# The first block's input projections as three fp32r products on split rows, with the norm factor applied at eviction

**Profile.** The page is one execution under the profiler, slowest core; times in us unless marked ns, Lnnn a source line. Parts: engine busy times, 40 slices in busy tenths (PEclk is TensorE's granted clock), DMA queues, the critical chain, the costliest instruction groups (busy, mean ns, idle before and its releaser), DMA issues.

```text
span 1264.8 us, 18014 instructions
## 1 busy us (share of the span) xinstructions
PE 1164.9 (92%) x7552; PEld 878.4 (69%) x7552; DVE 461.7 (37%) x945; ACT 396.5 (31%) x766; POOL 29.5 (2%) x46
## 2 busy tenths in 40 slices
PE   8999999999989999999999899877799998998775
PEld 7999999777568999999877745333278685443221
DVE  5665554530643665644363311000034612110001
ACT  5433334231462443444254311011024713110001
POOL 0000000200010000000200000000020000000000
PEclk9999999999989999999999899888799898998887
DMA  9755443632103555454474489999988536999996
GB/s 366 285 180 185 167 167 134 249 128 81 67 2 125 213 196 180 187 189 146 169 306 168 191 353 422 422 422 421 423 356 316 233 110 279 421 422 421 423 423 260
DMA packets 45910, 322.67 MB, mean 255 GB/s; under 512 B 5384, under 2 KB 5640, under 8 KB 7808
## 3 DMA queue, kind: packets, MB, share of 16 engines
q1 hardware_dynamic: 44304, 314.71, 63.2%
q0 software_dynamic: 688, 3.69, 0.8%
q10 hardware_dynamic: 832, 3.05, 0.7%
HBM read 320.36 MB, written 3.16 MB: 256 GB/s over the span
## 4 chain that ended last, share of the span: by engine, by line
PE 76%; DMA 17%; DVE 4%; issue 1%; ACT 1%; SPq 1%; ACTq 0%; DVEq 0%
PE bank L1113 10%; PE bank L1111 10%; PE bank L1112 10%; DMA arena<-in_stream 9%; DMA sm<-in_stream 9%; PE bank L1154 8%; PE bank L1121 7%; PE bank L1584 5%; PE bank L1563 3%; PE bank L1165 3%; PE bank L1603 3%; PE bank L1199 2%; PE bank L1175 2%; PE bank L1619 2%; PE bank L1294 1%
## 5 line engine op out<-in xcount | busy, mean ns | idle before, releaser
L1111 PE MATMUL bank<-r_hi,w_hi 128*128 128x272 f32 (+1 forms) x928 | 265.8, 286 | 0.0
L1113 PE MATMUL bank<-r_hi,w_lo 128*128 128x272 f32 (+1 forms) x928 | 265.3, 286 | 0.0
L1112 PE MATMUL bank<-r_lo,w_hi 128*128 128x272 f32 (+1 forms) x928 | 264.8, 285 | 0.0
L1716 DVE TENSOR_TENSOR w_lo<-ring,w_hi 128x2048 fp32r<-128x2048 f32 x65 | 148.9, 2292 | 117.8 <-ACT w_hi L750 117.8
L750 ACT ACTIVATE w_hi<-ring 128x2048 fp32r<-128x2048 f32 x65 | 124.5, 1917 | 207.0 <-PE bank L1113 207.0
L1111 PEld LDWEIGHTS bank<-r_hi,w_hi 128*128 128x128 f32 x928 | 175.9, 190 | 0.2
L1113 PEld LDWEIGHTS bank<-r_hi,w_lo 128*128 128x128 f32 x928 | 175.8, 189 | 0.0
L1112 PEld LDWEIGHTS bank<-r_lo,w_hi 128*128 128x128 f32 x928 | 175.4, 189 | 0.1
L1154 PE MATMUL bank<-xn,ring 128*128 128x256 f32 (+1 forms) x432 | 98.3, 385 | 0.0
L2102 DVE TENSOR_TENSOR arena<-arena,bank 128x256 f32<-128x256 f32 x16 | 6.7, 421 | 237.6 <-ACT arena L1007 237.6
L1154 PEld LDWEIGHTS bank<-xn,ring 128*128 128x128 f32 x432 | 81.3, 190 | 14.6 <-ACT sq L890 1.2
(11 more groups left out here) (328 smaller groups left out, 1498.6 us busy)
## 6 DMA issues: line engine op xcount, KB each, us to landing
ring<-in_stream SPq DMA_DIRECT2D x153, 1024.0 KB, 5.0
arena<-in_stream SPq DMA_DIRECT2D x74, 1024.0 KB, 26.3
sm<-in_stream SPq DMA_DIRECT2D x18, 1024.0 KB, 26.1
G<-in_stream SPq DMA_DIRECT2D x10, 1024.0 KB, 24.6
w_ukv<-in_stream SPq DMA_DIRECT2D x10, 1024.0 KB, 25.3
sq<-in_stream SPq DMA_DIRECT2D x10, 1024.0 KB, 26.1
xn<-in_stream SPq DMA_DIRECT2D x10, 1024.0 KB, 26.6
mixT<-in_stream SPq DMA_DIRECT2D x8, 1024.0 KB, 26.2
```

What stands on the lines that cost most here:

```text
L1111: mm(dst, w_high, x_high, start=first, stop=False)
L1112: mm(dst, w_high, x_low, start=False, stop=False)
L1113: return mm(dst, w_low, x_high, start=False, stop=last)
L1716: V.tensor_tensor(w_lo[:, q % 2, :], chunk((A_FFN1, A_FFN2)[f] + q), w_hi[:, q % 2, :].bitcast(F32), ALU.subtract).then_inc(S("w_lo_ready" ...
```

**Old kernel.**

| | before |
|---|---|
| device time, median of 3 (lowest to highest) | 1268.64 us (1268.47 to 1269.49) |
| profiled execution: time / span | 1266.63 us / 1264.8 us |
| PE busy | 1164.9 us, 92% |
| DVE busy | 461.7 us, 37% |
| ACT busy | 396.5 us, 31% |
| granted TensorE clock, mean | 0.953 |
| chain of waits, share by engine | PE 76%, DMA 17%, DVE 4% |
| low part of a weight chunk (L1716, DVE, 128x2048) | 2292 ns each |
| high part of a weight chunk (L750, ACT, 128x2048) | 1917 ns each |

**Task.**

```python
h = h + 0.5 * swiglu(rmsnorm(h, ffn1_norm), ffn1_w_gate, ffn1_w_up, ffn1_w_down)   # 272 rows: 16 meta tokens + 256
u = rmsnorm(h, mix_norm) @ w_in
qa, ka, va, qb, ckv, iq, ik, iw = split(u)
...
o_a = diff_attention(qa, ka, va, lam, bias_a, ...)       # 4 heads, two score maps each
q_lat = rmsnorm(einsum('blhd,hdc->blhc', qb, b_w_uk))
dots = einsum('bqhd,bkd->bqhk', iq, ik)                  # 8 index heads: the score that top_k selects by
score = einsum('bqh,bqhk->bqk', iw, relu(dots))
_, sel = top_k(score, 64)
o_b = attention of q_lat over the selected rows of c     # 4 heads
h = h + concat([o_a, o_b]) @ w_out
h = h + 0.5 * swiglu(rmsnorm(h, ffn2_norm), ffn2_w_gate, ffn2_w_up, ffn2_w_down)
```

**Modification.**

- The projections of the first block use `split_mm`: high and low fp32r parts of the rows (gain applied, norm factor not) and of each weight chunk. ScalarE writes the high parts, VectorE the low parts; the low part of a chunk overwrites the chunk in its slot, and the high parts take a piece of the arena and ring slots 4 and 5, so that the stream has four slots for these twelve chunks. The third chunk is split in its first 128 columns only.
- `xn` of this norm is gone. VectorE reads every unit's bank and multiplies the norm factor in (ScalarE did the copy before for units 4 and up); ScalarE squares what was written. The value units get the factor as a per-token scale on ScalarE, from a few small matmuls that turn it.
- The index dots use banks 4 to 7 in turn instead of 4 and 5, and the order of score adds, top-k rounds, splits and scalings on VectorE is interleaved by hand.
- The last 16 tokens' values are one 512-column product in three fp32r matmuls per k, in place of two 256-column fp32 matmuls per k.
- The first two chunks of the output product are issued ahead of the last attention units' turns.

```diff
-        ring = sb("ring", [P, NS, CH])
+        def both(name, shape):
+
+            space = nc.sbuf_tensor(name, shape, F32)
+            plain = space.__enter__()
+            space.__exit__(None, None, None)
+            return plain, sb(name + "_r", shape, F32R)
+
+        ring, ring_r = both("ring", [P, NS, CH])
         hT = sb("hT", [P, KT, T1])
-        xn = sb("xn", [P, KT, T1])
+        xn, hg_lo = both("xn", [P, KT, T1])
...
+            FR = 4 * CH + 2 * (KT + 4) * T1
+            QZ = AR - CH - 8 * T2
+            fr("below_rows", [P, QZ - KT * T1 - FR])
+            hg_hi = fr("hg_hi", [P, KT, T1])
+            fr("at_queries", [P, 8 * T2])
+            in_hi = [fr("in_hi", [P, CH])[:, :], ring_r[:, 4, :], ring_r[:, 5, :]]
 
...
@@ order of the ring's slots @@
-        turn = 0
+        turn, around = 0, list(range(NS))
         for n in range(NCHUNK):
             l = next((l for l in range(LAYERS) if MOE_AT[l] <= n < MOE_AT[l] + QUADS * QCH), None)
+            if n == A_IN1:
+                turn, around = 0, [3, 0, 1, 2]
+            if n == A_OUT1:
+                turn, around = 0, [3, 0, 1, 2, 4, 5]
+                last[4] = last[5] = ("proj_ready", U1)
             if l is None:
-                j = turn % NS
+                j = around[turn % len(around)]
                 turn += 1
             else:
-                j = moe_slots(slot_of[A_IN2[l]])[(n - MOE_AT[l]) % NS2]
-                turn = 0
+                if n == MOE_AT[l]:
+                    turn, around = 0, slot_of[A_IN2[l]:A_IN2[l] + NS]
+                j = moe_slots(around)[(n - MOE_AT[l]) % NS2]
...
@@ ScalarE @@
+            def in_high(d):
+                act.wait_ge(S("residual_ready"), d + 1)
+                copy(hg_hi[:, d, :], hT[:, d, :], ACT.Copy, scale=gain(G_NORM + KT + d)).then_inc(S("x_hi_ready"), 1)
+
+            def split_in(p):
+                w, hi = in_views(p)
+                loaded(act, A_IN1 + p)
+                in_part_free(act, p)
+                copy(hi, up_view(A_IN1 + p)[:, :, 0:in_cols(p)], ACT.Copy).then_inc(S("w_hi_ready"), 1)
+
+            def square_unit(u, dst, src):
+                first_saved(act, u)
+                copy(dst, src, ACT.Square).then_inc(S("square_saved"), 1)
 
...
             ffn(0)
+            split_in(0)
+            split_in(1)
+            split_in(2)
+            for d in range(KT):
+                in_high(d)
             squares(1)
+            split_in(3)
+            token_root(1)
+            split_in(4)
...
-            save(4, lambda: copy(iwT[0:8, :], bank[0][64:72, NMETA:T1], ACT.Copy, scale=IH ** -0.5),
-                 lambda: copy(ikT[0:64, :], bank[0][0:64, 0:T1], ACT.Copy),
-                 lambda: copy(ikT[64:128, :], bank[0][0:64, 0:T1], ACT.Copy))
+                copy(ql_sq[:, t, 0:T2], bank[4 + t % 2][:, 0:T2], ACT.Square).then_inc(S("square_saved"), 1)
+
             for t in range(2):
-                save(5 + 2 * t, lambda: copy(uT[:, 12 + t, :], bank[1 + 2 * t][:, 0:T1], ACT.Copy),
-                     lambda: copy(sq[:, 8 + t, :], bank[1 + 2 * t][:, 0:T1], ACT.Square))
-                if t == 0:
-                    save(6, lambda: copy(iw[:, 0:2, :], bank[2][:, 0:16].rearrange("p (t n) -> p t n", t=2), ACT.Copy))
-                for h in range(4):
-                    relu(4 * t + h)
-            for t in range(4):
-                save(8 + t, lambda: copy(uT[:, 8 + t, NMETA:T1], bank[t][:, 0:T2], ACT.Copy))
-                if t >= 2:
-                    for h in range(4):
-                        relu(4 * t + h)
+                square_unit(5 + t, sq[:, 8 + t, :], uT[:, 12 + t, :])
+            save(7, lambda: copy(iw[:, 0:2, :], bank[3][:, 0:16].rearrange("p (t n) -> p t n", t=2), ACT.Copy))
+            for h in range(4):
+                relu(h)
+            split_in(5)
+            for h in range(4):
+                relu(4 + h)
+            split_in(6)
+            for h in range(4):
+                relu(8 + h)
+            split_in(7)
+            for h in range(4):
+                relu(12 + h)
             act.wait_ge(S("bias_moved"), 16)
             act.dma_start(row_mat, row_consts).then_inc(S("rows_loaded"), 16)
             for t in range(4):
-                save(12 + t, lambda: copy(uT[:, t, NMETA:T1], bank[t][:, 0:T2], ACT.Copy),
-                     lambda: copy(sq[:, t, 0:T2], bank[t][:, 0:T2], ACT.Square))
+                square_unit(12 + t, sq[:, t, 0:T2], uT[:, t, NMETA:T1])
                 for j in range(2):
                     save_latent(2 * t + j)
+                if t in (0, 2):
+                    split_in(8 + t // 2)
             for t in range(4):
-                save(16 + t, lambda: copy(uT[:, 4 + t, :], bank[t][:, 0:T1], ACT.Copy),
-                     lambda: copy(sq[:, 4 + t, :], bank[t][:, 0:T1], ACT.Square))
-            save(20, lambda: copy(va[:, 0, 0:256], bank[0][:, 0:256], ACT.Copy))
+                square_unit(16 + t, sq[:, 4 + t, :], uT[:, 4 + t, :])
+                if t in (0, 2):
+                    split_in(10 + t // 2)
+
+            def value_copy(dst, src, t):
+                return copy(dst, src, ACT.Copy, scale=lamb[:, 5 + t:6 + t])
+
+            first_saved(act, 5)
+            save(20, lambda: value_copy(va[:, 0, 0:256], bank[0][:, 0:256], 0))
             take_root(bank[7][0:64, 0:T1], G_EPSH, "head_sums", 1)
-            save(21, lambda: copy(va[:, 1, 0:256], bank[1][:, 0:256], ACT.Copy))
-            save(22, lambda: copy(va[:, 0, 256:512], bank[2][:, 0:256], ACT.Copy))
-            save(23, lambda: copy(va[:, 1, 256:512], bank[3][:, 0:256], ACT.Copy))
+            save(21, lambda: value_copy(va[:, 1, 0:256], bank[1][:, 0:256], 1))
+            save(22, lambda: value_copy(va[:, 0, 256:512], bank[2][:, 0:256], 0))
+            save(23, lambda: value_copy(va[:, 1, 256:512], bank[3][:, 0:256], 1))
 
...
@@ TensorE @@
-                if n >= 2:
-                    pe.wait_ge(S("relu_ready"), n - 1)
-                mm(bank[4 + n % 2][0:nq, 0:L], uT[b:b + 64, 14 + h // 2, q0:q0 + nq], ikT[b:b + 64, 0:L],
+                if n == 3:
+                    pe.wait_ge(S("bias_rows_ready"), 1)
+                if n >= 4:
+                    pe.wait_ge(S("relu_ready"), n - 3)
+                mm(bank[4 + n % 4][0:nq, 0:L], uT[b:b + 64, 14 + h // 2, q0:q0 + nq], ikT[b:b + 64, 0:L],
                    start=True, stop=True).then_inc(S("dots_ready"), 1)
 
...
+            def in_bank(u):
+                return bank[5 + u - 4] if u in (4, 5) else bank[u % 4]
+
+            def in_unit(u, p, c0, T):
+                bank_free(u, 0)
+                pe.wait_ge(S("w_lo_ready"), IN_AT + p + 1)
+                w, hi = in_views(p)
+                c = slice(c0, c0 + P)
+                for k in range(KT):
+                    ins = split_mm(in_bank(u)[:, 0:T], hi[:, k, c], w[:, k, c],
+                                   hg_hi[:, k, T1 - T:T1], hg_lo[:, k, T1 - T:T1], k == 0, k == KT - 1)
+                ins.then_inc(S("proj_ready"), 1)
+
+            pe.wait_ge(S("w_lo_ready"), IN_AT + 1)
+            w, hi = in_views(0)
+            for u in range(2):
+                c = slice(P * u, P * u + P)
+                for k in range(KT):
+                    if u == 0:
+                        pe.wait_ge(S("x_hi_ready"), FIRST_IN + k + 1)
+                    mm(bank[u][:, 0:T2], hi[:, k, c], hg_hi[:, k, NMETA:T1], start=(k == 0), stop=False)
+                    mm(bank[u][:, 0:T2], w[:, k, c], hg_hi[:, k, NMETA:T1], start=False, stop=False)
+            for u in range(2):
+                c = slice(P * u, P * u + P)
+                for k in range(KT):
+                    if u == 0:
+                        pe.wait_ge(S("x_lo_ready"), FIRST_IN + k + 1)
+                    ins = mm(bank[u][:, 0:T2], hi[:, k, c], hg_lo[:, k, NMETA:T1], start=False, stop=(k == KT - 1))
+                ins.then_inc(S("proj_ready"), 1)
+            in_unit(2, 1, 0, T2)
+            late_norm(1)
+            pe.wait_ge(S("rb_loaded"), 32)
+            mm(bank[7][0:8, :], rb[:, :], bcst[:, C_OH:C_OH + ROW], start=True, stop=True).then_inc(S("small_psum"), 1)
+            in_unit(3, 1, P, T2)
+            in_unit(4, 2, 0, T1)
+            first_saved(pe, 0)
+            for t, (q0, nq) in enumerate(TOKENS1):
+                ins = mm(bank[4][0:nq, 2 * t:2 * t + 2], rstd[0:1, 0, q0:q0 + nq], ones[0:1, 0:2], start=True, stop=True)
+            ins.then_inc(S("small_psum"), 1)
+            in_unit(5, 3, 0, T1)
+            in_unit(6, 3, P, T1)
+            bank_free(7, 0)
+            first_saved(pe, 4)
+            for i in range(2):
+                ins = nc.tensor.transpose(bank[3][:, 8 * i:8 * i + 8], iwT[0:8, P * i:P * i + P], ident[0:8, 0:8])
+            ins.then_inc(S("proj_ready"), 1)
+            first_saved(pe, 5)
+            for h in range(4):
+                dots(h)
+            in_unit(8, 4, 0, T2)
+            for h in range(4):
+                dots(4 + h)
+            in_unit(9, 4, P, T2)
```

(195 more changed lines are left out.)

64 lines of the change are left out of this document (26 added, 38 removed).

**Predicted.** TensorE was taken to bound the kernel between 214 and 330 us, as long as VectorE and ScalarE keep pace. The terms -16.3 + 2.1 - 2 + 2.5 - 3 summed to -16.7 us, predicting 1252 us, range 1246 to 1258.

**After the run.**

| | before | after |
|---|---|---|
| device time, median (lowest to highest, runs) | 1268.56 us (1267.97 to 1269.49, 4) | 1257.27 us (1256.38 to 1258.61, 4) |
| profiled execution: time / span | 1266.63 / 1264.8 us | 1256.68 / 1254.8 us |

What follows compares the result with a forecast made beforehand.

Steps and rivals of the forecast that it cites:

- 23 projection units in fp32r: First block's projections on TensorE: sixteen units save 0.70 us each and seven save 0.73 us, together 16.3 us.
- last 16 tokens' values, 512 columns wide: Last tokens' value product: 3.63 us before, 24 matmuls of twice the width about 5.7 us after, so +2.1 us.
- index dots in four banks: Index dots within the projections: four banks give back TensorE's pauses of about half a microsecond each, about 2 us.
- new waits for VectorE: At the first dots and first latents: VectorE nearly keeps pace, with 2 to 3 us of new waits, summed as +2.5.
- output product ahead of the last turns: End of attention: the 1.67 us wait goes in part and the half-speed clock after it may shorten; 3 us, uncertain.
- the price of a unit: TensorE time per projection unit: 3.54 us in fp32 against 2.84 in fp32r at 256 columns, 3.75 against 3.02 at 272.
- the strong rival of the forecast: All 24 units: VectorE becomes the bottleneck, each chunk waiting 1.5 us or more, giving 1271 us; slower had chance 0.03.
- The new wait of 1.25 us for the last scores: Output product: the early product must itself wait until the last scores have been read; no separate size given.

**Why the prediction was right in direction and 5 us too hopeful.**

The forecast was 1252 us (1246 to 1258), 16.7 us less than before; the kernel took 1257.27 us, 0.7 us inside the upper end. The main cause of the speed-up is the one that was named. TensorE bounds the first block's projections, and three fp32r matmuls cost it less than one plain fp32 matmul: counted from each unit's first matmul to the start of what follows it, the profile has 70.9 us for 23 projection units that took 83.1 us before. With the output product put back behind the last turns and all else of the change kept, the kernel still took 9.1 us less than before (1258.98 against 1268.03 us, clear of noise). Within the projections no run separates the format from the dots' banks; there the profile's rows alone carry the split. Point by point, the terms that were summed and what the two profiles show:

| term, us | forecast | measured |
|---|---|---|
| 23 projection units in fp32r | -16.3 | -12.2 (-13.4 without the half clock in one of them) |
| latents between units, by their starts | 0 | -0.6 |
| last 16 tokens' values, 512 columns wide | +2.1 | +4.6 (+2.0 at full clock) |
| index dots in four banks | -2 | -4.2 |
| new waits for VectorE | +2.5 | +2.7, and 1.6 of half clock in the small products behind them |
| small products that turn the norm factor | 0 | +0.7 |
| half clock in the last spread of the norm factors | 0 | +0.5 |
| output product ahead of the last turns | -3 | -5.1 |
| later layers, unchanged | 0 | +2.2 |

The measured terms sum to -9.8 us; the spans differ by 10.0 us, and the rest lies in the two small stretches before and behind the projections.

**The step that was missing: new half clock.** Four places ran at half clock in the profile after and not in the one before: the small products behind the new wait (1.6 us), the unit behind them (1.2 us), the last spread of the norm factors (0.5 us) and the last tokens' values (2.6 us), 5.9 us together. No term stood for them; the forecast only counted on less half clock, at the output product. Without these 5.9 us and the later layers' 2.2 us the measured terms sum to -17.9 us, 1.2 us beyond the forecast -16.7. That nearness is partly luck, as it hides errors that cancel: the units, with the latents between them, saved 2.3 us less than forecast, the dots and the output product 4.3 us more. That the places struck change between executions was shown by the experiments (below, under what stays open).

**The mis-sized term: the price of a unit.** The two prices that were subtracted were not counted alike. A plain fp32 unit of 256 columns was taken as 3.54 us, a third of a timeline row of 10.63 us for three units. That row holds the tail of its last matmul and a longer gap at either end. An fp32r unit was taken as 24 bare spacings of 0.1185 us, 2.84 us. Sixteen bare spacings of plain fp32, 0.216 us each, are 3.45 us, so the format saves 0.61 us and not 0.70. At 272 columns it is 3.67 against 3.02 us, 0.65 us. For 16 and 7 units that makes 14.3 us where 16.3 had been forecast. The traces bear it out: a unit and the latents behind it went from 4.31 to 3.70 us, a unit between index dots from 3.65 to 3.03 us. The 23 units show 12.2 us, the latents 0.6 us and the half clock hides 1.2 us, 14.0 us in all. The 3.02 us of a unit beside small products is no price of changing the format: beside products of 64 rows or 32 columns the first and last gap are 0.1 us longer in fp32r (0.20 to 0.23 instead of 0.118 us) and in the plain fp32 of the kernel before (0.31 to 0.32 instead of 0.216 us).

The Trainium skill, "TensorE: Matmul & The Clock Gate", section "Back-to-back issue gap", gives N/2.4 + 2.5 ns for the isolated gap at full clock, by which we estimate 109 ns at 256 and 216 ns at 512 columns. The traces have 118.5 and 233 ns in streams where each matmul has its own weight load, and these decide.

**The index dots** gave back 4.2 us where 2 had been forecast. The forecast added up the four pauses as a timeline prints them, 0.48 to 0.65 us each, 2.1 us together. From its first dot to what follows, each group of eight dots became 1.0 to 1.1 us shorter (1.65 to 0.69 us for the first). A printed pause starts only at the end of the matmul before it, so the time by which a pause delays the next start is longer than what is printed.

**The last tokens' values** were sized right at full clock: 24 matmuls of 512 columns at 0.233 us are 5.6 us, 2.0 us more than the 3.6 us before. Five other profiles bear that out: moved behind a dense unit the product took 5.6 us, and in its old place it took 5.6 us in two profiles and 6.7 us in two others. In the profile of the kernel after it took 8.2 us at a mean clock of 0.65. In plain fp32 the two products for these tokens, 16 stationary columns each, had run side by side: 32 records in 3.63 us, 0.113 us apart where those of a full unit stand 0.22 us apart. The Trainium skill, "TensorEngine Tiling (Array Packing)", section "When to Use Tiling", describes that as column tiling for stationary operands of at most 64 columns; this trace agrees. The change gave that up, and this is why three cheaper matmuls lose to one dear one here.

**The waits for VectorE** were forecast in size and place, and too lightly argued: VectorE was busy for 53.4 us of the first 65 us, where the forecast had added up 58, but no such sum shows where in its order it has to rest. At the norm sum behind the index dots TensorE waited 3.25 us instead of 0.54 us. The cause is shown by experiments. VectorE rested 3.09 us for a high part that ScalarE wrote behind four relus, and from there until the last score had been added, 20 us later, its longest rest was 0.35 us (18.57 of 20.00 us busy). With that one ScalarE split moved ahead of the relus, nothing else changed, the wait fell to 0.63 us and the kernel took 1253.14 us. With 3.1 us of top-k work left out on VectorE the wait fell to 0.31 us (1255.15 us). The wait was not all won, though: with the split moved, TensorE waited 0.65 and 0.48 us at two later latents, so its pauses went from 3.25 to 1.76 us in sum. The first head sum came 3.5 us earlier than in the profile of the kernel after, but most of that is half clock (2.9 us), which fell behind the long wait in all three profiles that had it at this place and in none of the others. With another projection unit issued in the gap, the wait only moved, to 3.37 us at the next latents, and the kernel took 1256.69 us: VectorE's queue was late, not TensorE's order. So the strong rival of the forecast, that VectorE bounds the kernel through all units, did not come true. VectorE was the late engine once, at the end of 20 us in which it hardly rested.

**The output product ahead of the last turns** was undersized: 3 us, where its stretch fell by 5.1 us in the new kernel and by 5.1 us when it alone was changed in the kernel before (the whole kernel then took 1265.27 us against 1268.03). Put back in the new kernel, the stretch took 3.6 us longer, the 1.67 us wait was back, and the first 64 records of the product took 15.53 us instead of 14.05. The forecast priced the wait and a part of the clock. By the starts of the rows the waits give only 0.4 of the 5.1 us (1.67 us gone, 1.25 us new); 4.8 us are half clock that is gone, 1.8 of them in the product and 3.0 in the turns ahead of it. That the clock holds is not certain either: of six profiles with the product issued early, five ran this stretch at full clock, and one had half clock there without that wait (16.14 us for the same 64 records). The new wait of 1.25 us for the last scores was foreseen as a risk, and did not cost the gain.

**Later layers.** 2.2 us were given back in code that the change doesn't touch, 1.2 us of them in the first later layer's mixer with its attention at a granted clock of 0.92 instead of 0.95. That this comes from the change is not shown. The same stretch took 111.2 to 112.6 us in eight profiles of eight kernels, 111.37 before and 112.61 after; the first experts' stretch behind it took 220.4 to 223.6 us. From the end of the second feed-forward network to the end of the span the eight profiles have 671.6 to 677.6 us, and the one before is the shortest. A single profile can't hold a term of 2 us there.

**What stays open** is how often the clock falls in the projections of either kernel. The stretch of projections took 108.25 and 104.18 us in two profiles of the same instructions, and 115.10 and 118.06 us in two profiles of the plain fp32 ones, and the clock makes both differences. So the projections' own gain is 10.9 us between the two better profiles, where the profile after shows 6.85. What makes the clock fall in one execution and not in the next stays open.

**What to carry to other kernels.**

Price both matmul formats in the same way, as bare spacing times count or from start to start: a merged timeline row of the old format against the bare spacing of the new one made the saving per unit 0.70 us where it was 0.61. When a change moves eviction and splitting to VectorE and ScalarE, look in the new trace for the rest that comes before the wait, not for the wait itself: one queued instruction of ScalarE, moved forward, took 2.6 us off the wait (and 1.1 us of waiting came up later) where more TensorE work in the gap only shifted it. Don't merge two narrow products that run side by side in separate column groups into one wide one without pricing the pair as it runs.

**What the runs showed of the hardware.**

The granted clock of TensorE falls in the same small-product stretches in one execution and not in the next. The last tokens' values in plain fp32, same instructions, took 3.63 us in one profile and 6.08 us in another (clock 1.00 and 0.58), the fp32r form 5.6 us and 8.2 us (1.00 and 0.65). A 3.2 us idle time was followed by half clock in the kernel after (L1383 in 1.99 us) and in two experiments, while 3.37 us of idle time in another was not (latents in 1.30 us). The two levels are 2.4 and 1.2 GHz; before each fall in the first block's projections and attention TensorE had either waited (1.2 to 3.3 us) or run products of 32 rows. The Trainium skill, "TensorE: Matmul & The Clock Gate", section "What's actually happening", says that the watch on activity runs freely, so that the point of change differs between runs of one kernel; these rows agree. A difference of 2 to 4 us between two profiles of such a kernel is therefore no evidence until the clock of the stretch has been compared.

A change between products of 128 rows and 128 columns and products of 64 rows or 32 columns cost 0.1 us at either side, in plain fp32 (a gap of 0.31 to 0.32 us where 0.216 is usual) and in fp32r (0.20 to 0.23 where 0.118 is usual); between units and latents, all of 128 rows and columns, there was no such cost.
